# Thirteen of sixteen feed-forward pairs by seven products, with turned signs and another order of ScalarE's copies

**Profiler page.** How to read it: one execution, slowest core, us unless ns; L and a number is a source line. 1 busy time by engine, 2 the same in 40 slices (tenths; PEclk the granted TensorE clock), 3 DMA queues, 4 the chain that set the end, 5 groups by cost and what they waited for, 6 DMA issues and landing times.

```text
span 398.0 us, 5675 instructions
## 1 busy us (share of the span) xinstructions
PE 390.5 (98%) x2112; PEld 334.1 (84%) x2112; DVE 338.1 (85%) x443; ACT 254.5 (64%) x339; POOL 75.2 (19%) x73
## 2 busy tenths in 40 slices
PE   8999999999999999999999999999999999999993
PEld 6888888888988888889988888888888888888882
DVE  5599595899989786968667788999999999999967
ACT  6667578756554638546633677788778777777820
POOL 2049300037870205000005101010000000000001
PEclk9999999999999999999999999999999999999998
DMA  8997737743646281654444257777776767676002
GB/s 284 379 355 260 254 116 252 257 158 109 233 186 211 79 303 45 217 206 139 179 160 159 105 195 244 248 240 227 235 212 217 214 222 232 224 234 224 9 0 105
DMA packets 24737, 78.91 MB, mean 198 GB/s; under 512 B 1702, under 2 KB 3078, under 8 KB 20614
## 3 DMA queue, kind: packets, MB, share of 16 engines
q1 hardware_dynamic: 22592, 75.24, 54.0%
q0 software_dynamic: 1728, 3.15, 4.8%
q10 hardware_dynamic: 390, 0.17, 0.2%
HBM read 77.50 MB, written 1.05 MB: 197 GB/s over the span
## 4 chain that ended last, share of the span: by engine, by line
PE 96%; DVE 2%; DMA 1%; issue 0%; DVEq 0%; ACT 0%
PE bank L1590 17%; PE bank L1591 17%; PE bank L1592 17%; PE bank L1993 13%; PE bank L1664 12%; PE bank L2000 7%; PE bank L1668 6%; PE bank L1816 2%; PE bank L1596 1%; DMA raw<-in_lead 1%; PE bank L1770 1%; DVE X L1569 1%; PE bank L1803 0%; DVE stats L1557 0%; PE bank L1869 0%; PE bank L1921 0%
## 5 line engine op out<-in xcount | busy, mean ns | idle before, releaser
L1028 DVE TENSOR_TENSOR w_lo<-raw,w_hi 128x2048 fp32r<-128x2048 f32 x30 | 70.9, 2367 | 10.8 <-ACT w_hi L615 10.8
L615 ACT CAST w_hi<-raw 128x2048 fp32r<-128x2048 f32 x32 | 60.7, 1913 | 15.5 <-PE bank L1592 14.3
L1993 PE MATMUL bank<-actA,w_hi 128*128 128x512 f32 x224 | 55.8, 391 | 0.0
L1993 PEld LDWEIGHTS bank<-actA,w_hi 128*128 128x128 f32 x224 | 41.7, 188 | 9.6 <-ACT const L924 0.7
L1590 PE MATMUL bank<-w_hi,actB 128*128 128x512 f32 x108 | 42.9, 398 | 0.0
L1591 PE MATMUL bank<-w_lo,actB 128*128 128x512 f32 x108 | 42.2, 391 | 0.0
L1592 PE MATMUL bank<-w_hi,actB 128*128 128x512 f32 x108 | 42.1, 390 | 0.0
L1590 PE MATMUL bank<-w_hi,actA 128*128 128x512 f32 x96 | 37.9, 395 | 0.0
L1592 PE MATMUL bank<-w_hi,actA 128*128 128x512 f32 x96 | 37.4, 390 | 0.0
L1591 PE MATMUL bank<-w_lo,actA 128*128 128x512 f32 x96 | 37.4, 390 | 0.0
L1664 PE MATMUL bank<-actA,w_hi 128*128 128x512 f32 x140 | 34.3, 391 | 0.0
(11 more groups left out here) (249 smaller groups left out, 874.7 us busy)
## 6 DMA issues: line engine op xcount, KB each, us to landing
raw<-in_w_ff SPq DMA_DIRECT2D x32, 1024.0 KB, 5.4
raw<-in_w_in SPq DMA_DIRECT2D x10, 1024.0 KB, 6.6
raw<-in_w_xkv SPq DMA_DIRECT2D x8, 1024.0 KB, 5.1
raw<-in_w_mix_o SPq DMA_DIRECT2D x4, 1024.0 KB, 4.9
raw<-in_w_xq SPq DMA_DIRECT2D x4, 1024.0 KB, 5.1
raw<-in_w_xo SPq DMA_DIRECT2D x4, 1024.0 KB, 4.9
raw<-in_w_ff POOLq DMA_DIRECT2D x12, 256.0 KB, 5.5
raw<-in_lead SPq DMA_DIRECT2D x6, 384.0 KB, 5.2
```

The lines of the kernel that those rows point to most:

```text
L615: act.copy(dst, half_view(u)).then_inc(hi_done, 1)
L1028: dve.tensor_tensor(dst, half_view(u), hi_part.bitcast(f32), ALU.subtract).then_inc(lo_done, 1)
L1993: pe.matmul(b[:, :].rearrange("p (h s) -> p h s", h=2), hi[:, k, m * P:(m + 1) * P], actA[:, :, k, :], start=k == 0, stop=False, skip_grou ...
```

**Starting point.**

| what | value |
|---|---|
| median of 3 runs | 399.3 us (399.18 to 399.37) |
| profiled execution, its own time | 399.87 us |
| its span | 398.0 us |
| PE busy | 390.5 us (98%) |
| DVE busy | 338.1 us (85%); 9.90 of 10 us in most stretches from 255 to 305 us |
| ACT busy | 254.5 us (64%) |
| chain of work that ended last | PE 96%, DVE 2%, DMA 1% |
| granted clock from 200 to 385 us | 1.00 |

**Reference program.**

```python
def _sq_relu_mlp(h, w_ff1, w_ff2):
    return jnp.square(jax.nn.relu(h @ w_ff1)) @ w_ff2
...
        ff = _sq_relu_mlp(x, w_ff1[l], w_ff2[l])
        x = _layer_norm(DEEPNORM_ALPHA * x + ff, ln3_g[l], ln3_b[l])
```

**Modification.** Pair 1 becomes an S pair, so that there are one C pair, thirteen S pairs and two L pairs. The signs of the weight sums are turned (T2 = T3 - B11, and T1 and T4 are both T2 minus a block), so that T1 and T4 are made by one operation with T2 broadcast. The product P4 then enters with the other sign, so the plain pair 0 feeds it with negated blocks (`first_negative_high`, `first_negative_low`), its seed is -ALPHA times X, and two combinations at the end swap a sign. Two of the banks that up blocks used at the start are no longer used for that. ScalarE's loop has a new order: both roundings of raw weights first, then an emptying copy, the square, the second emptying copy, and only then the roundings of hidden values and of weight sums. The seeds of the banks and the order of DVE ahead of its loop are moved accordingly.

```diff
-KINDS = "CCSSSSSSSSSSSSLL"
+KINDS = "CSSSSSSSSSSSSSLL"
...
-SUM_B = {"T1": 4, "T2": 5, "T4": 6}
+SUM_B = {"T2": 4, "T1": 5, "T4": 6}
...
-C_PRODUCTS = [("P2", "A11", "B11"), ("P2", "A12", "B21"), ("P4", "A21", "B11"), ("P4", "A22", "B21"),
-              ("P5", "A21", "B12"), ("P5", "A22", "B22"), ("P3", "D1", "B12"), ("P3", "D2", "B22")]
+C_PRODUCTS = [("P2", "A11", "B11"), ("P2", "A12", "B21"), ("P5", "A21", "B12"), ("P5", "A22", "B22"),
+              ("P3", "D1", "B12"), ("P3", "D2", "B22"), ("P4", "-A21", "B11"), ("P4", "-A22", "B21")]
 P_BANK = {"P1": 0, "P2": 3, "P3": 2, "P4": 1, "P5": 4, "P6": 5, "P7": 6}
-UP_BANK = [7, 6, 0, 5]
+UP_BANK = [7, 6]
...
+            def first_negative_high():
+                act.wait_ge(first_a_hi, 1)
+                act.mul(negative[:, 0], hidden[0][:, 0:512].rearrange("p (m t s) -> p m t s", m=2, t=2)[:, :, 0],
+                        -1.0).then_inc(negative_hi, 1)
...
             seed_product("P2", X[:, 1, 512:1024])
-            act.wait_ge(difference_made, 1)
-            seed_product("P3", rows_difference)
             first_hidden(0)
             first_hidden(1)
             first_pieces_high()
             empty(2, 0)
+            wait_out(act, "ht0")
             seed_product("P5", X[:, 0, 0:512])
             first_differences_high()
-            hidden_high(1)
+            first_negative_high()
+            act.wait_ge(difference_made, 1)
+            seed_product("P3", rows_difference)
             empty(2, 1)
             down_high(1)
+            hidden_high(1)
+            wsum_high(1)
             for q in range(1, LAST_S):
                 up_high(q + 3)
+                down_high(q + 1)
+                empty(q + 2, 0)
                 square(q + 1)
-                empty(q + 2, 0)
-                down_high(q + 1)
+                empty(q + 2, 1)
                 hidden_high(q + 1)
                 wsum_high(q + 1)
-                empty(q + 2, 1)
...
-                dve.tensor_tensor(t2, t3, b11, ALU.add).then_inc(t2_made, 1)
+                dve.tensor_tensor(t2, t3, b11, ALU.subtract).then_inc(t2_made, 1)
                 dve.wait_ge(t2_made, r + 1)
-                dve.tensor_tensor(t1, t2, b22, ALU.subtract).then_inc(t1_t4_made, 1)
-                dve.tensor_tensor(t4, t2, b21, ALU.add).then_inc(t1_t4_made, 1)
+                dve.tensor_tensor(t1_t4, t2.unsqueeze(1).to_broadcast([P, 2, 512]), b22_b21, ALU.subtract)\
+                    .then_inc(t1_t4_made, 1)
...
+            first_square(1)
+            up_low(3)
             wait_full(dve, "cpv3")
             dve.tensor_tensor(rows_difference, X[:, 1, 0:512], X[:, 0, 0:512], ALU.subtract).then_inc(difference_made, 1)
-            first_square(1)
-            up_low(3)
             hidden_sums(0)
             first_pieces_low()
             hidden_sums(1)
             first_differences_low()
+            first_negative_low()
+            weight_sums(1)
+            down_low(1)
             hidden_low(1)
-            down_low(1)
             add_halves(2)
+            wsum_low(1)
```

More of the change, by code:

```diff
@@ L41 @@
 A21, A11, A22, A12 = range(4)
-KINDS = "CCSSSSSSSSSSSSLL"
+KINDS = "CSSSSSSSSSSSSSLL"
 S_PAIRS = [q for q in range(PAIRS) if KINDS[q] == "S"]
 S_A = {"A11": 0, "A22": 1, "A12": 2, "S3": 3, "S1": 4, "S2": 5, "S4": 6}
-C_A = {"A21": 0, "A11": 1, "A22": 2, "A12": 3, "D1": 4, "D2": 5}
+C_A = {"A21": 0, "A11": 1, "A22": 2, "A12": 3, "D1": 4, "D2": 5, "-A21": 0, "-A22": 1}
 N_RAW_A = {"S": 3, "C": 4, "L": 4}
@@ L308, in build @@
         blocks = [flatB[:, 0:1792], flatB[:, 1792:3584], shared("probsT", 0, 1792)]
+        negative = flatB[:, 3584:4096].rearrange("p (r b n) -> p r b n", r=2, b=2)
         sums_w = probs[:, 0:2048]
@@ L312, in build @@
                    w_lo[:, 0].rearrange("p h n -> p (h n)")[:, 0:3584]]
-        first_product, sixth_less_first, with_fifth, with_seventh = [sums_w[:, n * 512:(n + 1) * 512] for n in range(4)]
+        first_product, first_and_sixth, with_fifth, with_seventh = [sums_w[:, n * 512:(n + 1) * 512] for n in range(4)]
         rows_difference = with_seventh
@@ L373, in build @@
         difference_made = sem("difference_made")
+        negative_hi, negative_lo = sem("negative_hi"), sem("negative_lo")
         first_a_hi, first_a_lo = sem("first_a_hi"), sem("first_a_lo")
@@ L489, in _ @@
                         if KINDS[pair] == "S":
-                            sp.wait_ge(t1_t4_made, 2 * s_rank(pair) + 2)
+                            sp.wait_ge(t1_t4_made, s_rank(pair) + 1)
                 if kind == "down":
@@ L910, in wsum_high @@
                 r = s_rank(q)
-                act.wait_ge(t1_t4_made, 2 * r + 2)
+                act.wait_ge(t1_t4_made, r + 1)
                 if q == 1:
@@ L923, in empty @@
                     act.wait_ge(relu_done, p - 3)
-                act.copy(emptied_by[p % 2][:, m], bank[UP_BANK[n] if n < 4 else 7][:, :]).then_inc(up_free, 1)
+                act.copy(emptied_by[p % 2][:, m], bank[UP_BANK[n] if n < 2 else 7][:, :]).then_inc(up_free, 1)
             def square(p):
@@ L955, in first_relu, with seed_product @@
                 act.activation(emptied[:, t], bank[FILL[f"hid{t}"][0]][:, :], ACT.Relu).then_inc(freed(f"hid{t}"), 1)
-            def seed_product(name, src):
-                act.mul(bank[P_BANK[name]][:, :], src, ALPHA).then_inc(seeded, 1)
+            def seed_product(name, src, scale=ALPHA):
+                act.mul(bank[P_BANK[name]][:, :], src, scale).then_inc(seeded, 1)
             def first_hidden(t):
@@ L978, in _ @@
             act.wait_ge(ln_done, 8)
-            seed_product("P4", X[:, 0, 512:1024])
+            seed_product("P4", X[:, 0, 512:1024], -ALPHA)
             up_high(3)
@@ L1426, in weight_sums @@
                 v = half_view(u)
-                b11, b22, b21, t3 = [v[:, n * 512:(n + 1) * 512] for n in range(4)]
-                t1, t2, t4 = [sums_w[:, n * 512:(n + 1) * 512] for n in range(3)]
+                b11, t3 = v[:, 0:512], v[:, 1536:2048]
+                b22_b21 = v[:, 512:1536].rearrange("p (b n) -> p b n", b=2)
+                t2 = sums_w[:, 0:512]
+                t1_t4 = sums_w[:, 512:1536].rearrange("p (b n) -> p b n", b=2)
                 dve.wait_ge(t3_in[r % 2], 16 * (r // 2 + 1))
@@ L1488, in first_pieces_low, with first_negative_low @@
                                   ALU.subtract).then_inc(first_a_lo, 1)
+            def first_negative_low():
+                dve.wait_ge(negative_hi, 1)
+                dve.scalar_tensor_tensor(negative[:, 1], hidden[0][:, 0:512].rearrange("p (m t s) -> p m t s", m=2, t=2)[:, :, 0],
+                                         -1.0, negative[:, 0].bitcast(f32), ALU.mult, ALU.subtract).then_inc(negative_lo, 1)
             def first_differences_low():
@@ L1539, in _ @@
             dve.tensor_tensor(b, b, first_product, ALU.add).then_inc(corner_done, 1)
-            link(dve.tensor_tensor(sixth_less_first, product("P6"), first_product, ALU.subtract))
-            link(dve.tensor_tensor(with_fifth, product("P5"), sixth_less_first, ALU.add))
+            link(dve.tensor_tensor(first_and_sixth, product("P6"), first_product, ALU.add))
+            link(dve.tensor_tensor(with_fifth, product("P5"), first_and_sixth, ALU.add))
             b = product("P3")
@@ L1544, in _ @@
             add_halves(LAST_S + 2)
-            link(dve.tensor_tensor(with_seventh, product("P7"), sixth_less_first, ALU.add))
+            link(dve.tensor_tensor(with_seventh, product("P7"), first_and_sixth, ALU.add))
             dve.tensor_tensor(bank[P_BANK["P7"]][:, :], product("P5"), with_seventh, ALU.add).then_inc(corner_done, 1)
@@ L1548, in _ @@
             b = product("P4")
-            dve.tensor_tensor(b, b, with_seventh, ALU.subtract).then_inc(corner_done, 1)
+            dve.tensor_tensor(b, with_seventh, b, ALU.subtract).then_inc(corner_done, 1)
             def last_norm(t, names, before):
@@ L1983, in up_block @@
                 n = 2 * (p - 2) + m
-                b = bank[UP_BANK[n] if n < 4 else 7]
-                if n < 4:
-                    wait_out(pe, ("yt11", "yt10", "hid0", "ht1")[n])
+                b = bank[UP_BANK[n] if n < 2 else 7]
+                if n < 2:
+                    wait_out(pe, ("yt11", "yt10")[n])
                 else:
-                    pe.wait_ge(up_free, 1 if n == 4 else n)
+                    pe.wait_ge(up_free, 1 if n == 2 else n)
                 hi, lo = (v[:, 1, p % 2, :].rearrange("p (k n) -> p k n", k=8) for v in (w_hi, w_lo))
@@ L2005, in operands @@
                 at = (S_A if kind == "S" else C_A)[a]
-                if q == 0 and a.startswith("A"):
+                if a.startswith("-"):
+                    pe.wait_ge(negative_lo, 1)
+                elif q == 0 and a.startswith("A"):
                     pe.wait_ge(first_a_lo, 1)
@@ L2016, in operands @@
                 cut_a, cut_b = slice(at * P, (at + 1) * P), slice(at_b * 512, (at_b + 1) * 512)
+                if a.startswith("-"):
```

(9 more changed lines are left out.)

**After the run.** New time over old: 1.0020, so close to no change.

The change makes the kernel a little slower: 400.25 us (median of 22 runs, 399.9 to 400.98) against 399.4 us (22 runs, 399.06 to 400.07). The ratio is 1.0020 with a 95% interval of 1.0013 to 1.0026, so +0.85 us by the medians. The profiled executions have spans of 398.7 and 398.0 us.

A forecast was written before the change was run, and what follows sets the result against it. TensorE ran without gap and DVE was as full; TensorE's 1.2 us of gains would be lost waiting for DVE, which reaches the tail 1.4 us late against 1.0 us of slack: +0.4, so 399.7 us, range 398.4 to 400.5.

The forecast's parts named there:

- The gain on TensorE: Pair 1 on TensorE: seven products take 10.35 us instead of 11.02 for a plain pair, giving back 0.67 us.
- TensorE's waits: End of the kernel: TensorE's 1.2 us of gains are spent waiting for DVE, mostly in corner products after the last pair.
- start its loop 2.8 us late: DVE ahead of its loop: 4.6 us of added work, about 1.8 us of it taken up by idle time.
- about 0.5 us of waits: DVE on its way to the tail: about 0.5 us of small waits goes.
- reach the tail 1.4 us late: DVE at the tail: 2.8 us late at loop start, less about 0.07 us in each of twelve rounds and 0.5 us of waits.
- The slack that takes up this lateness: Tail: DVE's row at 382.92 ends at 383.61, TensorE needs it at 384.62, a slack of 1.0 us.
- TensorE's waits for late emptied banks: TensorE from about 359 us: late emptying costs about 0.3 us, 0.5 by the end, removable by ScalarE's new order.
- The way to a slower end: DVE's loop: without lead, DVE waits for roundings behind emptying copies, some 0.1 us in each round, giving 400.6 us.

**Why the prediction was right in its range and short in its size.**

The main cause of the measured +0.85 us: DVE does more work for a pair by seven products than for a plain one, it was already the slower partner of TensorE, and the end of the kernel follows it. From its first low half of up weights to its last DVE took 146.55 us instead of 144.98, 1.57 us more; with 1.05 us of DVE's work taken out of one late pair, and nothing else altered, the kernel took 399.04 us beside 399.58 of the kernel before, and the two waits for DVE among the corner products were gone. Taken apart in three steps, by the ratios: signs, merged sum and negated blocks alone give 0.6 us less than the kernel before; pair 1 by seven products on top of that, with ScalarE's old order, 2.3 us more; ScalarE's new order on top of both, 0.8 us less.

The lines of the kernel before that this rests on, by engine (TensorE, DVE, ScalarE):

```profile
348.87 2.11 PE L1993 MATMUL bank<-actA,w_hi 128*128 128x512 f32 x8
...
370.06 2.11 PE L1993 MATMUL bank<-actA,w_hi 128*128 128x512 f32 x8
...
383.26 0.39 PE L1590 MATMUL bank<-again 128*128 128x512 f32 x1
...
391.20 0.39 PE L1592 MATMUL bank<-w_hi,actB 128*128 128x512 f32 x1
```

```profile
372.57 2.28 DVE L1411 TENSOR_TENSOR w_lo<-raw,w_hi 128x2048 fp32r<-128x2048 f32 x1
...
381.54 0.70 DVE L1546 TENSOR_TENSOR bank<-bank,probs 128x512 f32<-128x512 f32 x1
```

```profile
356.61 0.94 ACT L943 CAST actB<-qk 128x896 fp32r<-128x896 f32 x1 [1.54 <-DVE qk L1474]
...
358.84 0.58 ACT L924 COPY probs<-bank 128x512 f32<-128x512 f32 x1
```

The prediction was 399.7 us, +0.4, where +0.85 was measured. It was made up of these steps.

- The gain on TensorE was said to be 0.67 us for the pair. It is: the pair fell from 11.02 to 10.35 us. As said, it never reached the end. TensorE's waits were said to be mostly among the corner products; 1.01 us are there, but 0.74 us more lie near 312 us, where an emptying copy of ScalarE stood behind a rounding that waited for an adding DMA. The prediction didn't have that wait; it cost nothing at the end, as with that copy put ahead of the rounding the wait was gone and the kernel took 400.05 us.
- DVE was said to start its loop 2.8 us late, to save 0.07 us a round, to lose about 0.5 us of waits and so to reach the tail 1.4 us late. It started 2.73 us late, a round takes 10.53 instead of 10.60 us, the one wait of the loop (0.39 us) is gone, and the tail is 1.52 us late (its last low half of hidden values starts at 384.44 instead of 382.92).
- The slack that takes up this lateness was said to be 1.0 us, so that 0.4 us would be left. The slack is right: in the kernel before, at the step where TensorE now waits last, DVE's combination ended at 382.24 and TensorE began at 383.26. What was mis-sized is what is left: TensorE's last matmul starts at 391.91 instead of 391.20, 0.71 us later. The lateness was 0.12 us more than said, and the restart was put at nothing: DVE's combination ends at 383.76, the waiting matmul starts 0.05 us later and takes 0.50 instead of 0.39 us, and the next follows after 0.34 instead of 0.23 us. The earlier wait (381.89) doesn't add to this, as TensorE has to wait again at 383.81. The medians add 0.14 us on top, which no line accounts for.
- TensorE's waits for late emptied banks in the kernel before (about 0.5 us) were read as a loss that the new order removes. The runs show that they were DVE's pace, by way of ScalarE. In the last rounds before the change TensorE took 21.19 us for two pairs (348.87 to 370.06), 10.60 each like DVE, instead of 10.35: ScalarE waited 1.54 us for DVE's sums of hidden blocks, until 356.61, made two roundings and only then emptied, from 358.84 to 359.42, the bank that TensorE took at 359.47. With ScalarE's old order the last matmul follows DVE's last low half of up weights by 18.63 us (391.20 - 372.57), in every kernel that was run; with the new one by 17.8. So the new order gives 0.8 us, once, and 1.57 us more of DVE less this 0.8 gives 0.77 us: by so much the last matmul comes later, counted from DVE's first low half of up weights (0.71 us counted from the start of the span).

The way to a slower end (DVE waiting in the loop behind emptying copies, put at 400.6 us; twelve rounds at 0.1 us on top of 399.7 would be 400.9) did not happen in the change, because DVE is late enough to find them done. It happens as soon as DVE is early: with pair 1 by plain products and ScalarE's new order DVE waited 1.28 and 0.29 us in one round and 0.29 us in the next for roundings behind such a copy, and the kernel took 400.92 us. So the parts don't add: beside the kernel before, signs and merged sum alone give a ratio of 0.9984; with the new order added 1.0039; with the seven products instead 1.0041; with both 1.0020. The prediction's sum had no such dependence: it took the new order as a gain whatever else changed, and the seven products as a cost whatever the order. For the whole change these two came out near the sum, which is in part luck; for the same kernel with pair 1 left plain the same way of counting gave 398.9 us, 2 us too little.

What stays open: whether an order of ScalarE that lets DVE keep its lead in the first rounds and empties banks early in the last ones would make the seven products of pair 1 pay. It wasn't tried.

**What to carry to other kernels.**

Before trading one engine's work for another's, compare their times for one round (here 10.60 us of DVE against 10.35 of TensorE): a chain at 96% on TensorE with DVE at 9.9 of 10 us busy can hide that TensorE's last rounds already take DVE's time. Saved matmuls then buy nothing, while added vector work is paid in full: with ScalarE's old order the seven products of one more pair took 1.85 us more of DVE, and the last matmul came 1.85 us later, both counted from DVE's first low half of up weights. In an engine that works in order, moving an operation ahead puts its waits ahead of all that follows; test such a reordering both with the partner early and with it late, as its sign can differ (here the ratio rose by 0.0055 with DVE early and fell by 0.0021 with it late). A lead of the preparing engine is only kept if nothing in the loop makes it wait for the consumer.

**What was not expected of the hardware.**

An operation of POOL with two inputs in on-chip memory held DVE: beside POOL's subtraction of 1536 elements a row (4.41 us), an addition of DVE that takes 0.69 us took 4.02. The Trainium skill, in "SBUF — State Buffer", section "SBUF: two separate sides", says that DVE and GpSimd share a port pair as an exclusive lock, taken also when a DVE operation has two SBUF inputs and the GpSimd operation reads SBUF, so that the second to start waits for the whole of the first. The trace agrees for this pair of operations: DVE's ended 0.55 us after POOL's.

One addition that makes two sums of 512 elements with a broadcast input takes 1.23 us, against 0.69 and 0.69; from start to start the three sums of a pair take 1.86 us instead of 1.93, so it saves 0.07 us and no more.

The adding DMA of 256 KB took 4.3 to 7.2 us from issue to landing within one execution (median 5.9), by the landing times of the writes into `raw` from 235 to 375 us. One that took 6.5 us held a rounding of ScalarE and the emptying copy behind it, and with them TensorE, by about 0.74 us. Putting that copy ahead of the rounding took the wait away, but left the time the same within the intervals, as DVE set the end.
